# Attention rows of a streaming encoder: the mask added to the bias on GpSimd, rows turned by a diagonal of inverse sums, and the 16 leftover keys of four rows turned as one tile

## The edit

GpSimd adds the prompt rows' mask to the bias, read backwards, three rows ahead of use in turn. It also makes a 128x128 diagonal of each item's inverse sums, and the turn becomes a product of the row with that diagonal, so VectorE's normalisation goes. The 16 leftover keys of a group's four rows are scaled into one 128x128 tile by VectorE, turned by one transpose into the bank of the group's last row, and spread by four copies of 32x128 into a tile that is zero elsewhere, which then is one operand for all four rows; the values of these keys are laid out to match. The pieces of high and low for samples go from two to four. The subtraction of the last group stands ahead of the last residual sums.

```diff
+            def rows_of_core(a):                               # GpSimd
+                pool.wait_ge(in_bias, 96 * (a + 1))
+                pool.wait_ge(vt_done, a + 1)
+                def biased(j):
+                    _, gp, (t, gi, r) = ITEMS[a][PROMPT[a][j]]
+                    keys = width(ITEMS[a][PROMPT[a][j]])
+                    pool.wait_ge(masks, 3 * a + 1 + t)
+                    if j >= 3:
+                        pool.wait_ge(lg_ready, IB[a] + PROMPT[a][j - 3] + 1)
+                    pool.tensor_tensor(bm[j % 3][:, 0:keys], backwards(bias_p[:, 4 * (2 * gp + gi) + r, 0:keys]), mask[t][:, 0:keys],
+                                       ALU.add).then_inc(biased_ready, 1)
+                j = 0
+                for n in range(N_IT[a]):
+                    while j < len(PROMPT[a]) and PROMPT[a][j] <= n + 2:
+                        biased(j)
+                        j += 1
+                    pool.wait_ge(rinv_ready, IB[a] + n + 1)
+                    if n >= 4:
+                        pool.wait_ge(tr_done, UB[a] + USE[a][n - 4][0] + 1)
+                    pool.tensor_scalar(diag[n % 4][:], ident, rinv[:, n % 8:n % 8 + 1], None, ALU.mult).then_inc(diag_ready, 1)
...
-                        pe.matmul(ps, ident_b[:], mask[t][:, 0:keys], start=True, stop=False)
-                        mm = pe.matmul(ps, q_t[:, 4 * gp + r, 128 * t:128 * t + 128], kz[:, gi, gp, 0:keys], start=False, stop=True)
+                        mm = pe.matmul(ps, q_t[:, 4 * gp + r, 128 * t:128 * t + 128], kz[:, gi, gp, 0:keys], start=True, stop=True)
...
-                    pe.wait_ge(pn_ready, IB[a] + n + 1)
-                    for i, (c, _) in enumerate(turned(ITEMS[a][n])):
-                        col = 256 * h + 128 * i
-                        mm = pe.transpose(bank[4 + k % 2][:, col:col + 128], lg[n % NL][:, c:c + 128], ident)
+                    pe.wait_ge(diag_ready, IB[a] + n + 1)
+                    ps = bank[4 + k % 2]
+                    for i, c in enumerate(turned(ITEMS[a][n])):
+                        mm = pe.matmul(ps[:, 128 * (h + i):128 * (h + i) + 128], lg[n % NL][:, c:c + 128], diag[n % 4][:],
+                                       start=True, stop=True)
+                    if s == 3:
+                        f = fours(a, g)
+                        pe.wait_ge(few_ready, 4 * FB[a] + 4 * f + 4)
+                        mm = pe.transpose(ps[:, 256:384], few[f % 2][:], ident)
...
+                    if len(GROUPS[a][g]) == 4:
+                        pe.wait_ge(few_copied, FB[a] + fours(a, g) + 1)
...
-                            pe.matmul(ps[:, cols], v_c[:, b, v], p[:, 0, cols], start=True, stop=False)
-                            mm = pe.matmul(ps[:, cols], v_tok[:, 4, v], p[:, 1, cols], start=False, stop=True)
+                            if n == 0:
+                                pe.matmul(ps[:], v_tok[:, 3 + b // 4, v], few_t[g % 2][:], start=True, stop=False)
+                            mm = pe.matmul(ps[:, cols], v_c[:, b, v], p[:, 0, cols], start=False, stop=(n == 3))
...
+                def few_keys(n):                                # VectorE
+                    kind, gp, _ = ITEMS[a][n]
+                    if kind == "meta":
+                        return
+                    f, s = fours(a, GROUP_OF[a][n]), slot_of(a, n)
+                    if f >= 2:
+                        dve.wait_ge(tr_done, UB[a] + USE[a][LAST[a][fourth(a, f - 2)]][0] + 1)
+                    dve.wait_ge(rinv_ready, IB[a] + n + 1)
+                    c = 0 if kind == "prompt" else PAST
+                    nc.vector.tensor_scalar(few[f % 2][:, 32 * s:32 * s + 16], lg[n % NL][:, c:c + 16], rinv[:, n % 8:n % 8 + 1], None,
+                                            ALU.mult).then_inc(few_ready, 1)
+                def few_out(g):
+                    kind, gp, what = GROUPS[a][g][0]
+                    p = pt[gp][buffer_of(a, g)]
+                    turned = p[:, 2, 384:512] if kind == "prompt" and what[0] else p[:, 1, 128:256]
+                    dve.wait_ge(pt_copied, uses_upto(a, g))
+                    if g >= 2:
+                        dve.wait_ge(pv_done, GB[a] + g - 1)
+                    dve.wait_ge(zeroed, ZEROED * (a + 1))
+                    for s in range(4):
+                        at_s = slice(32 * s, 32 * s + 32)
+                        ins = nc.vector.tensor_copy(few_t[g % 2][at_s, SLOT_COL[s]:SLOT_COL[s] + 128], turned[at_s, :])
+                    ins.then_inc(few_copied, 1)
...
                 for n in range(N_IT[a] + LAG_LO):
+                    for g, e in enumerate(LAST[a]):
+                        if e + LAG_PV == n and len(GROUPS[a][g]) == 4:
+                            few_out(g)
                     if n < N_IT[a]:
                         reduced(n)
+                    if 0 <= n - 2 < N_IT[a]:
+                        few_keys(n - 2)
...
-                        normalise(n - LAG_NORM)
+                        inverse(n - LAG_NORM)
+                    if n == N_IT[a] + LAG_LO - 1:
+                        low(len(LAST[a]) - 1)
```

More of the change, by code:

```diff
@@ L130 @@
 GB = [0, len(GROUPS[0])]
+PROMPT = [[n for n, it in enumerate(ITEMS[a]) if it[0] == "prompt"] for a in range(2)]
+PB = [0, len(PROMPT[0])]
 def buffer_of(a, g):
@@ L139, in turn_uses @@
     at, k = [], 0
[L140 to L147, removed]
+    for its in GROUPS[a]:
+        kind, _, what = its[0]
+        for s in range(len(its)):
+            if kind == "meta" or (kind == "prompt" and what[0]):
+                at.append((k, 0, True))
+                k += 1
+            else:
+                at.append((k, s % 2, s % 2 == 1))
+                k += s % 2
     return at, k
@@ L152, with slot_of, fourth @@
 UB = [0, N_USE[0]]
+def slot_of(a, n):
+    g = GROUP_OF[a][n]
+    return n - (LAST[a][g] - len(GROUPS[a][g]) + 1)
+SLOT_COL = (0, 256, 128, 384)
+def fourth(a, k):
+    return [g for g, its in enumerate(GROUPS[a]) if len(its) == 4][k]
 def out_groups(a):
@@ L244, in program @@
         gate_s, up_s, silu_s, hid_s = (sb(n, [128, T]) for n in ("gate_s", "up_s", "silu_s", "hid_s"))
+        rsq = cursor[0]
+        v_p = at("v_p", [128, 2, 12, 32], F32, rsq)
         sq, sqsum, std, rstd = (sb(n, [128, T]) for n in ("sq", "sqsum", "std", "rstd"))
@@ L263, in program @@
         fin = sb("fin", [128, 8])
+        few = [sb(f"few{n}", [128, 128]) for n in range(2)]
         top8 = sb("top8", [128, 3, 8])
@@ L271, in program @@
         ident = cst[:, C_ID:C_ID + 128]
+        bm = [at("bm0", [128, NP_TOK], F32, rsq), at("bm1", [128, NP_TOK], F32, rsq + 1088), sb("bm2", [128, NP_TOK])]
+        diag = [at(f"diag{n}", [128, 128], F32, rsq + 2176 + 512 * n) for n in range(4)]
         R = Region(rh, hbytes)
@@ L284, in program @@
         bias_m = R.sb("bias_m", [128, 2, META])
+        rk = R.at
         ki_s = R.sb("ki_s", [128, NB, KEYS_S])
+        few_t = [at(f"few_t{n}", [128, 512], F32, rk + 2048 * n) for n in range(2)]
         work = [R.sb("work_a", [128, KEYS_A]), R.sb("work_b", [128, KEYS_B]), R.sb("work_s", [128, KEYS_S + PAD_S])]
@@ L358, in program @@
         in_bias = sem("in_bias")
-        zeroed, ZEROED = sem("zeroed"), 6 + NL
+        zeroed, ZEROED = sem("zeroed"), 7 + NL
         scores_copied = sem("scores_copied")
@@ L379, in program @@
         lg_done, lg_ready = sem("lg_done"), sem("lg_ready")
-        ex_done, pn_ready = sem("ex_done"), sem("pn_ready")
+        ex_done, diag_ready = sem("ex_done"), sem("diag_ready")
+        rinv_ready, biased_ready = sem("rinv_ready"), sem("biased_ready")
         tr_done = sem("tr_done")
@@ L383, in program @@
         pv_done = sem("pv_done")
+        few_ready, few_copied = sem("few_ready"), sem("few_copied")
+        v_spread = sem("v_spread")
         o_hi, o_ready = sem("o_hi"), sem("o_ready")
@@ L411, in turned @@
             if kind == "prompt":
[L412 to L415, removed]
+                return [META, META + 128] if what[0] else [META]
+            return [0]
         def dense_bank(a, k):
@@ L421, in logit_bank, with fours @@
             return bank[(TILE0[LAYER_OF_A[a]] + 15 + n % 2) % 4]
+        GROUPS4 = [sum(len(its) == 4 for its in GROUPS[a]) for a in range(2)]
+        FB = [0, GROUPS4[0]]
+        def fours(a, g):
+            return sum(len(its) == 4 for its in GROUPS[a][:g])
         def uses_upto(a, g):
@@ L470, in out_views @@
                 c = S0 + NQ * what
-                return [(ps[rows[gi], :].rearrange("p (b g r q) -> p g r b q", b=4, g=2, r=4)[:, gi],
-                         dst[rows[gi], h, c:c + 64].rearrange("p r (b q) -> p r b q", b=4)) for gi in range(2)]
+                return [(ps[rows[gi], :].rearrange("p (b1 b2 g r q) -> p g r b2 b1 q", b1=2, b2=2, g=2, r=4)[:, gi, :, b2],
+                         dst[rows[gi], h, c:c + 64].rearrange("p r (b2 b1 q) -> p r b2 b1 q", b2=2, b1=2)[:, :, b2])
+                        for gi in range(2) for b2 in range(2)]
```

(106 more changed lines are left out.)

## The computation

```python
s_idx = jnp.einsum('qhd,sd->qhs', qib, kis) * IDX_DIM ** -0.5
score = jnp.where(adm, jnp.einsum('qh,qhs->qs', wib, relu(s_idx)), -inf)
_, idx = lax.top_k(score, n_sel)                  # 64 keys for the prompt, 36 for a sample
logits = jnp.einsum('qgrd,qkgd->qgrk', qg, ks[idx]) * HEAD_DIM ** -0.5
logits = logits + rel_table[rel_bucket(k_pos[idx] - qp[:, None])]
p = softmax(where(ok, logits, NEG_INF))
o = einsum('qgrk,qkgd->qgrd', p, vs[idx])         # then o @ w_o
```

## Where the time went without the edit

| | us |
|---|---|
| time, median of 3 runs (1787.81 to 1787.93) | 1787.86 |
| the profiled execution: time, span | 1787.89, 1786.1 |
| TensorE busy, of the span | 1769.6 (99%) |
| VectorE, ScalarE, GpSimd busy | 1066.6 (60%), 716.3 (40%), 212.9 (12%) |
| 78 to 130 us: TensorE, VectorE, ScalarE, GpSimd busy | 50.96, 40.25, 32.91, 0.00 |
| 130 to 178 us: the same | 46.97, 31.18, 28.84, 3.32 |
| 1400 to 1480 us: the same | 78.49, 54.44, 53.06, 0.00 |

### One profiled run, no edit

The page is one execution under the profiler, slowest core; times in us unless marked ns, Lnnn a source line. Parts: engine busy times, 40 slices in busy tenths (PEclk is TensorE's granted clock), DMA queues, the critical chain, the costliest instruction groups (busy, mean ns, idle before and its releaser), DMA issues.

```text
span 1786.1 us, 27858 instructions
## 1 busy us (share of the span) xinstructions
PE 1769.6 (99%) x10034; PEld 1733.9 (97%) x10034; DVE 1066.6 (60%) x1856; ACT 716.3 (40%) x1139; POOL 212.9 (12%) x258
## 2 busy tenths in 40 slices
PE   9999999999999999999999999999999999999998
PEld 8988999999999999999999999999999889999998
DVE  7876855544487755554476655554457867555533
ACT  5365433333378433333232333333323664333331
POOL 5000300001115400001100200000140004000011
PEclk9999999999999999999999999999999999999999
DMA  8311333333333433334433333333455113433441
GB/s 304 125 36 60 119 120 126 118 119 129 119 117 106 135 129 117 120 115 141 130 118 129 119 118 117 117 119 128 136 171 180 60 48 102 133 129 118 130 138 62
DMA packets 63844, 216.96 MB, mean 121 GB/s; under 512 B 7153, under 2 KB 8769, under 8 KB 63521
## 3 DMA queue, kind: packets, MB, share of 16 engines
q1 hardware_dynamic: 59520, 202.25, 34.3%
q0 software_dynamic: 3280, 12.12, 2.3%
q10 hardware_dynamic: 976, 1.70, 0.3%
HBM read 212.38 MB, written 3.66 MB: 121 GB/s over the span
## 4 chain that ended last, share of the span: by engine, by line
PE 92%; DVE 4%; ACT 3%; issue 1%; DMA 0%; DVEq 0%; ACTq 0%
PE bank L703 27%; PE bank L702 27%; PE bank L701 27%; PE bank L901 1%; PE bank L878 1%; PE bank L857 1%; PE bank L859 1%; PE bank L858 1%; DVE w_lo L1310 1%; PE bank L920 1%; ACT w_hi L1028 1%; PE bank L884 1%; PE bank L927 0%; PE bank L804 0%; PE bank L928 0%
## 5 line engine op out<-in xcount | busy, mean ns | idle before, releaser
L701 PE MATMUL bank<-a_hi,w_hi 128*128 128x400 f32 (+2 forms) x1936 | 673.4, 348 | 1.6 <-DVE w_lo L1310 1.1
L1310 DVE TENSOR_TENSOR w_lo<-raw,w_hi 128x1024 fp32r<-128x1024 f32 x382 | 490.3, 1288 | 306.7 <-ACT w_hi L1028 305.1
L702 PE MATMUL bank<-a_lo,w_hi 128*128 128x400 f32 (+2 forms) x1936 | 666.0, 344 | 0.0
L703 PE MATMUL bank<-a_hi,w_lo 128*128 128x400 f32 (+2 forms) x1936 | 665.3, 344 | 0.0
L1028 ACT ACTIVATE w_hi<-raw 128x1024 fp32r<-128x1024 f32 x382 | 399.9, 1052 | 345.6 <-PE bank L703 338.0
L701 PEld LDWEIGHTS bank<-a_hi,w_hi 128*128 128x128 f32 (+1 forms) x1936 | 362.5, 187 | 6.0 <-issue 1.9
L703 PEld LDWEIGHTS bank<-a_hi,w_lo 128*128 128x128 f32 (+1 forms) x1936 | 364.9, 188 | 0.7
L702 PEld LDWEIGHTS bank<-a_lo,w_hi 128*128 128x128 f32 (+1 forms) x1936 | 362.7, 187 | 2.6
L703 PE MATMUL bank<-h_hi,w_lo 128*128 128x400 f32 (+1 forms) x704 | 240.8, 342 | 0.0
L702 PE MATMUL bank<-h_lo,w_hi 128*128 128x400 f32 (+1 forms) x704 | 240.1, 341 | 0.0
L701 PE MATMUL bank<-h_hi,w_hi 128*128 128x400 f32 (+1 forms) x704 | 239.2, 340 | 0.0
(11 more groups left out here) (255 smaller groups left out, 1754.4 us busy)
## 6 DMA issues: line engine op xcount, KB each, us to landing
raw<-in_w_all SPq DMA_DIRECT2D x382, 512.0 KB, 3.4
bias_p<-rel_scratch POOLq DMA_DIRECT2D x2, 2176.0 KB, 10.6
k_s<-in_ck_t POOLq DMA_DIRECT2D x4, 512.0 KB, 8.5
v_c<-in_cv POOLq DMA_DIRECT2D x2, 1024.0 KB, 15.5
ki_s<-in_cki_t POOLq DMA_DIRECT2D x4, 256.0 KB, 5.5
x<-in_x_t SPq DMA_DIRECT2D x2, 400.0 KB, 6.3
x<-in_x_t ACTq DMA_DIRECT2D x2, 400.0 KB, 6.8
out_v_t<-v_f POOLq DMA_DIRECT2D x2, 400.0 KB, 5.1
```

The source lines that it names most:

```text
L701: pe.matmul(out, wh, hi[:, kc, c0:T], start=(first and n == 0), stop=False)
L702: pe.matmul(out, wh, lo[:, kc, c0:T], start=False, stop=False)
L703: mm = pe.matmul(out, wl, hi[:, kc, c0:T], start=False, stop=(last and n == len(blocks) - 1))
L1310: nc.vector.tensor_tensor(w_lo[:, s, :], raw[:, s, :], w_hi[:, s, :].bitcast(F32), ALU.subtract).then_inc(lo_ready, 1)
```

## Expected

TensorE was taken to bound the kernel, busy 50.96 of 52 us in the first attention loop's first half. Removed 11.1 less added 6.5 gave 4.6 us less; with 2.2 us of waits, 1787.9 became 1785.5 us, range 1781.5 to 1791.5.

## Measured

The kernel now needs 0.53% more time.

The changed kernel took 1797.66 us (median of 5, 1797.42 to 1798.26) against 1787.91 us for the kernel before on the same chip: a ratio of 1.0053, 95% interval 1.0039 to 1.0068. It is 9.75 us slower; the forecast was 1785.5 with a range up to 1791.5. The profiled execution has a span of 1795.7 us (before 1786.1).

What follows compares the result with a forecast made beforehand.

Steps and rivals of the forecast that it cites:

- I allow 2.2 us of TensorE waits over 24 groups.: Attention loops: allowance for new TensorE waits, 2.2 us, set against the net 4.6 us less work.
- the spread's place in the order: On VectorE, the copies sit between ScalarE's copy and the values, ahead of the next row's reduction.
- that other side: VectorE, held at the spread, delays the next reduction 0.4 us in 24 groups: 9.6 us, 1792.9; chance of slower 0.27.
- VectorE's busy time: VectorE loses 98 normalisations, 31 us, but gets 96 small products and 96 copies, estimated at 38 us.
- the wide sample product: Eight sample groups: four products and a wide one at 0.5 us replace eight of 0.225, saving 3.2 us.
- The mask products: TensorE's mask products of 64 prompt rows, moved into GpSimd's bias sum: 5.9 us removed.
- the 24 turned tiles: TensorE's turned tiles of leftover keys, added by the change: 2.6 us more.
- the waits ahead of w_o: Each attention's last subtraction now precedes the residual sums, for which TensorE waited 2.4 us; 2.0 counted as saved.
- A turn by a product: Product of 0.225 us replaces 0.11 us transposes: even for short rows and samples, +3.7 us for 32 long rows.
- the shorter end: End of each attention: last subtraction ahead of the residual sums, 2.0 us counted of 2.4 us waited.

## Review

### Why the prediction was wrong

**The main cause.** The change puts a new link between the turned tiles and the values: ScalarE copies the bank, then VectorE spreads the leftover keys by four copies (0.9 us), and only then may TensorE begin the group's values. TensorE waited for it at 12 of the 24 groups of four rows, 9.3 us by the trace. With the same copies made into a tile that nobody reads, and the values not waiting, the kernel took 1787.75 us in place of 1797.66: 9.9 us, which is the whole slowdown (9.75).

**Why the spread is late.** Mostly by GpSimd's sums of bias and mask. With the sums left out the kernel took 1791.81 us; with the sums made as before but read by nobody, 1797.99. So it isn't that VectorE waits for a sum's result, nor that sums make the turns late, since TensorE's waits for diagonals were 1.8 us in both: a sum on GpSimd holds VectorE's small instructions. A product of 0.23 us on VectorE took 0.72 while a sum of 0.71 us ran beside it, and four copies took 1.56 in place of 0.90. This happens just ahead of the spread or in it, where TensorE has no slack. The Trainium skill, SBUF — State Buffer, section Who interferes with whom, says that the two engines share a pair of ports as an exclusive lock, which some instructions of VectorE take, copies and scalings among those that can, and that the one that comes second waits for the whole instruction. The trace agrees for the sums, with the held product ending 0.04 us after the sum, but not for the diagonals: with the sums left out, 56 of the spread's copies ran beside one, and none took over 0.23 us. The remaining 4 us or so are the length of the chain: with GpSimd idle in the loop the kernel still took 1791.85 us, with 4.1 us of waits at the values.

**The step that failed: "I allow 2.2 us of TensorE waits over 24 groups."** The waits at the values alone were 9.3 us. The forecast had named the spread's place in the order and looked for its cost in VectorE's next reduction, 0.4 us in each group as the worst case, 1792.9 us. The direction of that other side was right, the mechanism was not: with the copies still in their place on VectorE but read by nobody the slowdown was gone, and leaving them out altogether took the kernel only from 1787.75 to 1786.51 us. The forecast counted VectorE's busy time (38 us added against 31 taken; VectorE was busy 9 us more over the kernel), and no line added up the chain's latency against the time TensorE gives it. The trace of the kernel before held a sign of it, in the loading of weights ahead of the values, which waited for the copy at two groups (PEld is TensorE's weight load):

```profile
PEld bank L927 <- ACT pt L1159: 0.6, 2, 0.3
```

There a spread of 0.9 us behind the copy could not be free. Nor did it ask whether GpSimd, busy 0.00 us of the loop's first 52 us before and 32.7 after, would leave VectorE's durations as they were.

**A term that was mis-sized: the wide sample product.** It was put at 0.5 us, saving 3.2 in all. It took 0.86, and a sample group 1.75 us in place of 1.79, so 0.3 was saved. The estimate came from prompt values of 256 columns at 0.126 us a pass (twelve in 1.51 us; to the next start it is 1.45). These are products on 64 columns of the array each, and by their starts in the trace of the kernel before they run two at a time: the second of a pair starts 0.007 us after the first, the next pair 0.216 us after this pair. So a pass of 256 columns takes 0.216 us, which makes 0.43 for one of 512 and 0.86 for two. Four times the product of 128 columns, at 0.225 us, would have given 0.9.

**What was right.** The mask products were worth the 5.9 us counted; the 24 turned tiles cost 2.5 (counted 2.6); the waits ahead of w_o, counted as 2.0 of 2.4 us, went altogether. A turn by a product takes 0.22 us, so the turns cost some 3.9 us more as counted. With the wide product corrected, the sum is 5.9 - 3.9 - 2.5 + 0.3 = -0.2, so TensorE has 0.2 us more to do, and the shorter end gives 2.4 back: a gain of 2.2 us, not 4.6. With the spread's wait taken away the kernel took 1787.75 us, the same as the one before within what the runs resolve. There TensorE waited 2.7 us for diagonals, against 1.5 us for reductions before, and the dense products in the two loops took 83.8 us from start to next start against 83.0 before. These 1.2 and 0.8 us are the rest of the sum; why the dense products take longer was not tested.

### What to carry to other kernels

When work moves off a full engine onto others, write down the latency of the chain that comes back to it, in each engine's program order, and compare it with the steps left in between; busy shares of 60 and 18% say nothing of it. In these runs a small VectorE instruction that read no bank could take the length of a GpSimd sum that it met (0.23 us became 0.72), while GpSimd's diagonals stretched one to 0.37 at most. So look which instructions of the two engines meet, and count helper work on GpSimd as free only where VectorE's next result has slack. Price a wide product from a row of the same array width; rows of half the width may be two at a time.

### What the runs showed of the hardware

- GpSimd is held by VectorE as well: the diagonal has a median of 0.606 us and took 1.73 where it met VectorE's weight subtraction of 1.23 us at 82.46; it began at 82.47 and ended with the turn waiting 0.94 us for it. All 14 diagonals of over 1.4 us in the trace of the changed kernel met such a subtraction; none of the others took over 0.65. The reductions out of the bank kept their 0.31 and 0.44 us beside GpSimd's sums.
- A pass of 512 float32 columns over the whole array took 0.43 us, so 0.84 ns a column. Passes of 256 columns on 64 array columns each came in pairs every 0.216 us, also 0.84 ns a column, with two at a time. The Trainium skill, TensorEngine Tiling, section Key Properties, says that different tiles of the array can execute products in parallel. The trace agrees: the second of a pair starts 0.007 us after the first, and each lasts 0.38.
